# Two-block network on one core: the seven-product form in all six feed-forward stages, 1/rms moved within four of them, PSUM waits moved

## The diff under test

- `ffn_stage`'s helpers become methods of `Seven`, and `rms_ffn_stage` uses them too: all but the first four of its 44 gate and up tiles are made by seven half products a pair (20 pairs), in the same three phases with the down projection split between them. Its stream is packed as before by `seven_jobs`.
- In `rms_ffn_stage` VectorE multiplies 1/rms to each quarter of the gate before the Silu (`dve_scale`); the up tiles stay without it, and VectorE multiplies it to the results of the down projection (`residual`). GpSimd's multiplication and its hidden low parts are gone; VectorE makes the low parts. The input combinations of the seven products are made at the stage's head.
- In all six stages the waits for a PSUM bank sit at the product that writes it: the join of quarter 12 of the pair two before is awaited at S1 (it was at A11), that of quarter 11 at A12. The four classical tiles use banks 0 to 3. The order of VectorE's work in a pair is changed.

```diff
+    def bank(self, n, kind):
+        return self.C.bank[((0, 1, 2), (3, 6, 7))[n % 2]["YXZ".index(kind)]][:, 0:self.HALF]
...
+    def pe_product(self, pe, S, n, kind, to, start, stop):
+        nc, s, out = self.nc, self.SLOT[kind], self.bank(n, to)
+        pe.wait_ge(S.part_low, self.made(kind, n))
+        if n == 0 and kind in self.needs:
+            pe.wait_ge(S.t_low, self.needs[kind])
+        for q in range(4):
+            at = slice(q * P, (q + 1) * P)
+            x = self.operand(kind, q)
+            nc.tensor.matmul(out, self.hi[:, s, at], x[0], start=start and q == 0, stop=False, skip_group_check=True)
+            nc.tensor.matmul(out, self.hi[:, s, at], x[1], start=False, stop=False, skip_group_check=True)
+            mm = nc.tensor.matmul(out, self.lo[:, s, at], x[0], start=False, stop=stop and q == 3,
+                                  skip_group_check=True)
+        mm.then_inc(S.part_done, 1)
+
+    def pe_a22(self, pe, S, n):
+        pe.wait_ge(S.copied, self.copied(3, n))
+        self.pe_product(pe, S, n, "A22", "Y", False, True)
+
+    def pe_s4(self, pe, S, n):
+        pe.wait_ge(S.joined, self.joined("22", n))
+        self.pe_product(pe, S, n, "S4", "Z", False, True)
+
+    def pe_pairs(self, pe, S, f):
+        a, b = self.first[f], self.last[f]
+        for n in range(a, b + 1):
+            if n >= 2:
+                if n % 2:
+                    pe.wait_ge(S.quarter_hid, self.quarter("21", n - 2))
+                else:
+                    pe.wait_ge(S.quarter_scaled if self.rstd is not None else S.quarter_gated,
+                               self.quarter("21", n - 2))
+            elif n:
+                pe.wait_ge(S.hid_ready, self.hid0)
+            else:
+                pe.wait_ge(S.gate_ready, 2 + 2 * self.skip)
+            self.pe_product(pe, S, n, "A11", "Y", True, False)
+            if n >= 2:
+                pe.wait_ge(S.joined, self.joined("11", n - 2))
+            self.pe_product(pe, S, n, "A12", "X", True, True)
+            if n > a:
+                self.pe_a22(pe, S, n - 1)
+            pe.wait_ge(S.copied, self.copied(1, n))
+            self.pe_product(pe, S, n, "S2", "Y", False, False)
+            if n > a:
+                self.pe_s4(pe, S, n - 1)
+            if n >= 2:
+                pe.wait_ge(S.joined, self.joined("12", n - 2))
+            elif n == 0:
+                pe.wait_ge(S.hid_ready, self.hid0 - 1)
+            self.pe_product(pe, S, n, "S1", "Z", True, False)
+            pe.wait_ge(S.copied, self.copied(2, n))
+            self.pe_product(pe, S, n, "S3", "Y", False, False)
...
+    def pe_down(self, pe, S, f):
+        b, end = self.last[f], PHASES[f][1]
+        tiles = 2 * (end - PHASES[f][0])
+        c = self.ahead + self.classic + DT * f
+        pe.wait_ge(S.low_ready, c + 1)
+        pe.wait_ge(S.residual_done, 1 + DT * f)
+        pe.wait_ge(S.hid_low, 2 * end)
+        for q in range(tiles - 2):
+            self.pe_down_tile(pe, S, f, 0, q, q == 0, False)
+        self.pe_a22(pe, S, b)
+        self.pe_s4(pe, S, b)
+        pe.wait_ge(S.low_ready, c + 2)
+        pe.wait_ge(S.residual_done, 2 + DT * f)
+        for q in range(tiles - 2):
+            self.pe_down_tile(pe, S, f, 1, q, q == 0, False)
+        pe.wait_ge(S.hid_low, 1 + 2 * end)
+        self.pe_down_tile(pe, S, f, 0, tiles - 1, False, False)
+        self.pe_down_tile(pe, S, f, 1, tiles - 1, False, False)
+        pe.wait_ge(S.hid_low, 2 + 2 * end)
+        self.pe_down_tile(pe, S, f, 0, tiles - 2, False, True)
+        self.pe_down_tile(pe, S, f, 1, tiles - 2, False, True)
+        for d in range(2, DT):
+            pe.wait_ge(S.low_ready, c + d + 1)
+            pe.wait_ge(S.residual_done, 1 + DT * f + d)
+            for q in range(tiles):
+                self.pe_down_tile(pe, S, f, d, q, q == 0, q == tiles - 1)
...
+    def act_silu(self, act, S, q, n):
+        t, c = self.at(q)
+        src = self.gated[:, t, c]
+        if self.rstd is not None:
+            act.wait_ge(S.quarter_scaled, self.quarter(q, n))
...
+    def dve_scale(self, dve, S, q, n):
+        if self.rstd is None:
+            return
+        t, c = self.at(q)
+        if q == "21":
+            dve.wait_ge(S.part_done, self.done("A22", n))
+            if n:
+                dve.wait_ge(S.quarter_hid, self.quarter("21", n - 2))
+            src = self.bank(n, "Y")
+        else:
+            dve.wait_ge(S.joined, self.joined(q, n))
+            src = self.gated[:, t, c]
+        self.nc.vector.tensor_tensor(self.gated[:, t, c], src, self.rstd[:, c],
+                                     ALU.mult).then_inc(S.quarter_scaled, 1)
...
+    def dve_pairs(self, dve, S, f, opening=None):
+        a, b = self.first[f], self.last[f]
+        c = self.classic + DT * f
+        for n in range(a, b + 1):
+            up = n % 2
+            if n == 0 and opening:
+                opening()
+            if n < b:
+                self.dve_sum(dve, S, "S1", n + 1)
+                self.dve_sum(dve, S, "S2", n + 1)
+            if n > a:
+                self.dve_join(dve, S, "22", n - 1)
+            if n < b:
+                self.dve_part(dve, S, "A11", n + 1)
+            if n > a and up:
+                self.dve_scale(dve, S, "22", n - 1)
+            if n < b:
+                self.dve_part(dve, S, "A12", n + 1)
+            if n > a and not up:
+                self.dve_multiply(dve, S, "22", n - 1)
+            self.dve_join(dve, S, "11", n)
+            if n == b:
+                self.dve_low(dve, S, c, self.down_at[f])
+            if not up:
+                self.dve_scale(dve, S, "11", n)
+            self.dve_part(dve, S, "A22", n)
+            if n > a:
+                if up:
+                    self.dve_scale(dve, S, "21", n - 1)
+                else:
+                    self.dve_multiply(dve, S, "21", n - 1)
+            if up:
+                self.dve_multiply(dve, S, "11", n)
+            if n < b:
+                self.dve_sum(dve, S, "S3", n + 1)
+                self.dve_part(dve, S, "S2", n + 1)
+            else:
+                self.dve_low(dve, S, c + 1, self.down_at[f] + 1)
+            self.dve_part(dve, S, "S4", n)
+            if n > a:
+                self.dve_join(dve, S, "12", n - 1)
+            if n < b:
+                self.dve_sum(dve, S, "S4", n + 1)
+            if n > a and up:
+                self.dve_scale(dve, S, "12", n - 1)
+            if n < b:
+                self.dve_part(dve, S, "S1", n + 1)
+            if n > a and not up:
+                self.dve_multiply(dve, S, "12", n - 1)
+                self.dve_hidden(dve, S, f, self.group(n - 1), 1)
+            if n < b:
+                self.dve_part(dve, S, "S3", n + 1)
+            if n > a and not up:
+                self.dve_hidden(dve, S, f, self.group(n - 1), 0)
+        self.dve_join(dve, S, "22", b)
+        self.dve_multiply(dve, S, "22", b)
+        self.dve_multiply(dve, S, "21", b)
+        self.dve_hidden(dve, S, f, self.group(b), 1)
+        self.dve_join(dve, S, "12", b)
+        self.dve_multiply(dve, S, "12", b)
+        self.dve_hidden(dve, S, f, self.group(b), 0)
...
-                    a, b = V.first[f], V.last[f]
-                    for n in range(a, b + 1):
-                        if n >= 2:
-                            if n % 2:
-                                pe.wait_ge(S.quarter_hid, V.quarter("21", n - 2))
-                            else:
-                                pe.wait_ge(S.quarter_gated, V.quarter("21", n - 2))
-                            pe.wait_ge(S.joined, V.joined("12", n - 2))
-                        elif n == 0:
-                            pe.wait_ge(S.gate_ready, 4)
-                        product(n, "A11", "Y", True, False)
-                        product(n, "A12", "X", True, True)
-                        if n > a:
-                            a22(n - 1)
-                        pe.wait_ge(S.copied, V.copied(1, n))
-                        if n == 0:
-                            pe.wait_ge(S.t_low, 3)
-                        product(n, "S2", "Y", False, False)
-                        if n > a:
-                            s4(n - 1)
-                        product(n, "S1", "Z", True, False)
-                        pe.wait_ge(S.copied, V.copied(2, n))
-                        product(n, "S3", "Y", False, False)
...
+        V = Seven(nc, ctx, C, 1, {"S2": 3, "A22": 4}, C.rstd)
+        H, ahead, last_phase = V.HALF, V.ahead, len(PHASES) - 1
+        hidden, gated = V.hidden, V.gated
+        early, late = slice(0, H), slice(H, T)
+        t_a, t_b, t_c = V.sums[:, 0:2, :].rearrange("p a (b n) -> p (a b) n", b=2), V.tail, V.copies
+        t_d = ctx.enter_context(sbuf(nc, "t_last", [P, 4, H], F32))[:, :, :]
...
+                rstd_chain(nc, C, act, S, C.bank[summed or 6])
+                for q in range(4):
+                    for x, at in ((t_a, early), (t_c, late)):
```

(161 more changed lines are left out.)

777 lines of the change are left out of this document (352 added, 425 removed).

## What the kernel has to compute

```python
def swiglu(x, w13, w2):
    a, b = jnp.split(x @ w13, 2, axis=-1)
    return (jax.nn.silu(a) * b) @ w2

def swiglu_2(x, w_gate, w_up, w_down):
    return (jax.nn.silu(x @ w_gate) * (x @ w_up)) @ w_down

def second_block(x, ...):
    ...
    h = x
    for i in range(DEPTH):
        h = h + 0.5 * swiglu_2(rmsnorm(h, ffn1_norm[i]), ffn1_w_gate[i], ffn1_w_up[i], ffn1_w_down[i])
        ...
        h = h + y @ w_out[i]
        h = h + 0.5 * swiglu_2(rmsnorm(h, ffn2_norm[i]), ffn2_w_gate[i], ffn2_w_up[i], ffn2_w_down[i])
        ...
```

## Where the time went without the edit

| | |
|---|---|
| median of 3 runs | 3596.53 us (3596.45 to 3596.96) |
| the profiled execution, its time / its span | 3596.28 us / 3594.5 us |
| granted TensorE clock, mean | 0.995 |
| TensorE matmul busy | 3470.0 us (97%), 17188 matmuls |
| VectorE busy | 1861.5 us (52%) |
| ScalarE busy | 1427.0 us (40%) |
| GpSimd busy | 418.7 us (12%) |

### One profiled run, no edit

How to read it: one execution, slowest core, us unless ns; L and a number is a source line. 1 busy time by engine, 2 the same in 40 slices (tenths; PEclk the granted TensorE clock), 3 DMA queues, 4 the chain that set the end, 5 groups by cost and what they waited for, 6 DMA issues and landing times. The chain is left out here.

```text
span 3594.5 us, 45464 instructions
## 1 busy us (share of the span) xinstructions
PE 3470.0 (97%) x17188; PEld 2823.0 (79%) x17212; DVE 1861.5 (52%) x2779; ACT 1427.0 (40%) x2212; POOL 418.7 (12%) x338
## 2 busy tenths in 40 slices
PE   9999899999999999999999999999999998999998
PEld 7787788877778986888886688886888886678886
DVE  3386767666676766333266733325333257733335
ACT  4343534444553535332344533225332244533324
POOL 0001000010200001221001022102221001022102
PEclk9999999999999999999999999999999999999999
DMA  4201222322022322333220132313233220123322
GB/s 146 87 1 36 76 94 90 96 88 81 24 77 94 101 87 72 99 94 112 84 84 19 53 99 94 117 64 94 94 99 104 84 85 23 53 94 99 111 70 76
DMA packets 80376, 292.63 MB, mean 81 GB/s; under 512 B 8912, under 2 KB 11728, under 8 KB 79952
## 3 DMA queue, kind: packets, MB, share of 16 engines
q1 hardware_dynamic: 79632, 289.31, 25.1%
q10 hardware_dynamic: 576, 1.05, 0.1%
HBM read 288.22 MB, written 2.10 MB: 81 GB/s over the span
## 5 line engine op out<-in xcount | busy, mean ns | idle before, releaser
L158 DVE TENSOR_TENSOR w_low<-w_raw,w_high 128x1024 fp32r<-128x1024 f32 (+3 forms) x395 | 500.9, 1268 | 1220.8 <-ACT w_high L153 1220.7
L192 PE MATMUL bank<-x_high,w_high 128*128 128x512 f32 x2216 | 870.4, 393 | 20.0 <-DVE w_low L158 7.2
L194 PE MATMUL bank<-x_high,w_low 128*128 128x512 f32 x2216 | 863.1, 389 | 0.0
L193 PE MATMUL bank<-x_low,w_high 128*128 128x512 f32 x2216 | 862.9, 389 | 0.0
L153 ACT CAST w_high<-w_raw 128x1024 fp32r<-128x1024 f32 (+3 forms) x395 | 421.6, 1067 | 759.9 <-PE bank L194 750.2
L192 PEld LDWEIGHTS bank<-x_high,w_high 128*128 128x128 f32 x2216 | 416.4, 188 | 120.3 <-DVE w_low L158 11.1
L193 PEld LDWEIGHTS bank<-x_low,w_high 128*128 128x128 f32 x2216 | 416.6, 188 | 86.8 <-issue 1.7
L194 PEld LDWEIGHTS bank<-x_high,w_low 128*128 128x128 f32 x2216 | 416.2, 188 | 87.0
L192 PE MATMUL bank<-hidden_high,w_high 128*128 128x512 f32 x1056 | 411.7, 390 | 6.4 <-DVE w_low L1175 6.4
L193 PE MATMUL bank<-hidden_low,w_high 128*128 128x512 f32 x1056 | 411.0, 389 | 0.0
L194 PE MATMUL bank<-hidden_high,w_low 128*128 128x512 f32 x1056 | 410.8, 389 | 0.0
(11 more groups left out here) (609 smaller groups left out, 5185.4 us busy)
## 6 DMA issues: line engine op xcount, KB each, us to landing
w_raw<-in_stream SPq DMA_DIRECT2D x413, 512.0 KB, 3.5
w_raw<-in_stream SPq DMA_DIRECT2D x64, 704.0 KB, 4.0
w_raw<-in_stream SPq DMA_DIRECT2D x32, 384.0 KB, 3.1
w_raw<-in_stream SPq DMA_DIRECT2D x4, 576.0 KB, 3.8
dft_positions<-in_dft SPq DMA_DIRECT2D x2, 1024.0 KB, 4.8
w_raw<-in_stream SPq DMA_DIRECT2D x16, 128.0 KB, 2.1
out<-result SPq DMA_DIRECT2D x4, 512.0 KB, 2.7
h<-in_x ACTq DMA_DIRECT2D x4, 256.0 KB, 6.4
```

Of the source, the lines that this page charges most:

```text
L158: self.nc.vector.tensor_tensor(self.lo[:, j % 2, 0:size], self.raw[:, j % RAW_SLOTS, 0:size], self.hi[:, j % 2, 0:size].bitcast(F32), ALU. ...
L192: nc.tensor.matmul(out, lhs[0], rhs[0], start=start, stop=False)
L193: nc.tensor.matmul(out, lhs[0], rhs[1], start=False, stop=False)
L194: return nc.tensor.matmul(out, lhs[1], rhs[0], start=False, stop=stop)
```

## On the chip

The edit cost 3.8% of the run time.

The changed kernel takes 3738.41 us (median of 4, 3729.30 to 3742.08) against 3596.74 us before: a ratio of 1.0385, 95% interval 1.0372 to 1.0398. It is slower by 142 us. The profiled execution took 3739.07 us, its span was 3737.3 us, and the mean granted clock 0.993 (0.995 before). That difference is worth at most some 0.002 x 3737 = 7 us, an estimate, so the clock doesn't explain the loss.

What follows compares the result with a forecast made beforehand. TensorE was taken to set the time where the change acts. Minus 36 us in old pairs, minus 46 us in converted pairs and plus 28 us for stage openings gave about minus 54 us: 3543 us, range 3505 to 3590.

Steps and rivals of the forecast that it cites:

- The floors: On TensorE, the 84 half-product matmuls of a pair need 10.1 us; the classical form takes 10.9 us a pair.
- Minus 36 us for the moved wait: The 40 existing seven-product pairs fall from about 11.1 to 10.2 us as quarter 12's join wait moves from A11 to S1.
- Minus 46 us for the converted pairs: The 80 pairs of the four converted stages go from 10.9 to about 10.35 us, with little slack left on VectorE.
- Plus 28 us for heads and phases: Each converted stage pays an estimated 7 us for preparing input combinations behind four classical tiles and three up/down crossings.
- The way in which it could be slower: VectorE's one queue falls behind the 10.1 us pair: converted pairs at 11.6 us, about 3660 us; chance of slower 0.11.

## Review

### Why the prediction was wrong

The prediction was 3543 us (3505 to 3590) with 0.86 for faster. The kernel takes 3738.4 us against 3596.7 us, slower by 3.85%.

The main cause of the measured outcome: VectorE and ScalarE, each working strictly in its program's order, hand work back and forth several times a pair, and the conversion added a leg (VectorE's 1/rms multiplication ahead of every Silu of the gate) to queues in which ScalarE makes the high parts behind a Silu they have nothing to do with. A pair of a converted stage takes 12.2 us by that, against 10.9 us classical. With nothing but ScalarE's order changed, so that high parts and copies stand ahead of the Silu and the hidden high part, a pair takes 10.3 us and the kernel 3573.6 us: 165 us less with the same work on every engine. Of these, about 33 us belong to the two stages of the first block, where the poor order stood before the change too (3588.5 us without the conversion, 3556.0 us with the better order as well), and 132 us to the four converted stages (1581.0 us in sum against 1449.4 us).

Point by point:

- **The floors were right.** The sum took 10.1 us for the 84 half-product matmuls of a pair and 10.9 us for the classical form. In the better order pairs of the first block take 10.1 us, and a classical stage is as long as before, 360.9 us. The Trainium skill ("TensorE: Matmul & The Clock Gate", section "Back-to-back issue gap") gives N/2.4 + 2.5 ns as the gap of a single matmul in isolation, and says that it counts too little for small N where every matmul has its weight load; by it 256 columns would take 109 ns, an estimate. The trace has 120 ns in the float32 products of this kernel, each with its own weight load, and the measurement decides. By that formula the seven-product form would look better than it is.
- **Minus 36 us for the moved wait: this step failed.** It took the wait that showed (TensorE at A11 for VectorE's join of quarter 12, 0.7 and 1.3 us) for the cause, and assumed that nothing stood close behind it. With only the first block's part of the change in the kernel (the moved waits and VectorE's new order, not told apart) the gain was 8.4 us: A11 no longer waits, and S3 waits 0.9 us and A22 0.75 us, every other pair each, for ScalarE's copy. The pair was set by the loop of VectorE and ScalarE, and the join was only the place where TensorE met it. The converse shows it too: in ScalarE's better order, putting the wait back at A11 changed the time by 0.9 us (3574.5 against 3573.6 us). Nor did it help much to take away the next wait that the trace named: moving only the copy for which S3 waited left 3732.5 us, at a somewhat lower granted clock, and TensorE waited at A22 instead. The gain itself was there to be had, by another change: with ScalarE's better order and no conversion the kernel takes 3556.0 us, 41 us less than before, and TensorE waits for nothing in the steady pairs of the first block.
- **Minus 46 us for the converted pairs: this step failed, and it is the large one.** It judged VectorE by the amount of its work, 8.6 us a pair and 9.4 us with the scaling, against 10.1 us, and concluded that it just fits, with pairs of 10.35 us. The amount was right: 9.6 us busy a pair in the changed kernel. What was left out are the idle times between hand-overs: in 7.7 pairs of a converted stage VectorE stood idle for 20.0 us, 17.2 us of it for high parts, and in the better order for 6.5 us. In the first block of the kernel before it was already 16.8 us, 13.3 us of it for high parts. With the gate's scaling left out, a pair fell to 10.9 us and the kernel to 3643.3 us: 95 us for an operation whose work is 5.3 us in 7.7 pairs, or 55 us in 80 pairs.
- **Plus 28 us for heads and phases: right in kind, too small.** Seven us a stage were set for it. On average of the four stages, the head of four classical tiles takes 24.9 us in the changed kernel where the classical form has 23.1 us for the same tiles, and the down projection in three parts 127.2 us against 119.7 us: 9 us a stage, or 37 us. In the better order the two are 25.3 and 128.4 us, 11 us a stage, and the pairs give back 9 us (217.7 us for 40 tiles classically, at 0.227 us a matmul, and 208.7 us by half products). So the converted stages are no shorter even in the good order, 1449.4 us against 1441.8 us in sum, and the kernel takes 3573.6 us with the conversion and 3556.0 us without it and the same order in the first block. The other half of these 18 us lies outside the four stages; its cause stays open.
- **The way in which it could be slower had been named**: VectorE with everything in one queue falls behind, pairs at 11.6 us, 3660 us. Its direction was right, its size short (12.2 us), and its chance, 0.11, too low. It put the danger in the amount of VectorE's work, and the runs put it in the waits between the engines. The row that bore on it was there: VectorE in the old seven-product stage was busy only 60.3 of 80 us and still late with its join. An engine that is late and idle at once waits for something itself, here in a loop of hand-overs, and its share of busy time didn't tell how that loop would take one more leg. The Trainium skill ("Trainium Architecture — The Big Picture", section "Inside one NeuronCore") says that each engine has its own instruction stream and that they synchronize only through semaphores; the trace agrees, with ScalarE standing 3.34 us at one Silu while a high part that needed nothing from VectorE stood behind it.

What stays open: no run shows which of the moves in ScalarE's order is worth how much, beyond the copy's, or what an order would give that also shortens the heads and the phase ends. Nor does a run leave the hidden low parts with GpSimd, which would take work out of VectorE's queue. The rest in the converted pairs, 10.3 against 10.1 us, is a wait of 0.37 us on average before every other A22.

### What to carry to other kernels

When the engine that sets the time waits for a helper that is late and yet idle a fifth of the time (16.8 of 85.6 us in the kernel before), look for what the helper waits for in turn, before moving any wait: follow the ball through both queues for one period, and count the idle time in it. In an in-order queue, put work whose inputs are ready ahead of work that waits for the other engine; here that alone was worth 165 us, and moving the wait that the trace named about 8 us. A transformation that saves 7% of TensorE's time on part of a stage (10.1 against 10.9 us a pair) has to be set against its heads and phase ends with their own numbers: here 9 us saved and 11 us paid in each stage.

### What the runs showed of the hardware

Half the columns cost more than half the time: 512 columns repeat every 0.227 us (239.46 us for the 1056 gate and up matmuls of a stage without waits) and 256 columns every 0.120 us. So a form with 12.5% fewer columns is 7% to 8% shorter at the best (84 x 0.120 = 10.1 us against 48 x 0.227 = 10.9 us).

Where a kernel's runs spread here, the longer time came with the lower granted clock. The changed kernel took 3729.3 us at 0.996, 3737.8 and 3739.1 us at 0.993 and 3742.1 us at 0.992; the one with the copy alone moved took 3724.2 us at 0.986, 3732.1 us at 0.981, 3732.9 us at 0.980 and 3739.9 us at 0.979. The kernel without the conversion in the better order had 0.996 in all four runs and spread over 0.8 us.
